# Products of constants in TensorE's planned waits, in a decoder block on eight cores

### What is the reference?

```python
h = modulate(rmsnorm(x, norm1_w), shift1, scale1)      # shift, scale, gate from silu(c) @ w_ada
q, k, v, g, lr, cb, cc, cx, ga, gb = split(h @ w_in)
log_a = log_sigmoid(lr @ w_gate_up + b_gate) / 16
o = gla_chunked(q, k, v, log_a)                        # gated linear attention, 4 heads
y_a = (rmsnorm(o) * silu(g)) @ w_proj_a
y_b = (cb * causal_conv3(cc * cx)) @ w_proj_b
x = x + gate1 * ((sigmoid(ga) * y_a + sigmoid(gb) * y_b) @ w_out)
h2 = modulate(rmsnorm(x, norm2_w), shift2, scale2)
x = x + gate2 * (square(relu(h2 @ w_mlp1)) @ w_mlp2)
return rmsnorm(x, final_norm_w)
```

### Which lines change?

`schedule` now also notes for each operation how long its engine stands idle ahead of it in the model. If that is a TensorE operation (not its first) that overwrites a bank, and the modelled idle time holds at least three products after 1 us is taken off, that many products `ident` x `smask` (128x128 by 128x512, bf16, both constants) are emitted ahead of it. They write the bank that the operation then overwrites, with its first product's `start=True`. The model's cost of a casting load falls from 6.1 to 5.8 us, that of the two uncast loads to 5.2 us.

```diff
-            order.append((i, engs.index(e)))
+            idle = 0.0 if dma is not None else st - free[e]
+            order.append((i, engs.index(e), idle))
...
-        for i, c in order:
+    def emit_all(self, order, fill):
+        for i, c, idle in order:
             engs, fns, reads, writes, dma, _ = self.ops[i]
+            n = int((idle - 1.0) / 0.2155)
+            if engs[c] == "pe" and n > 2 and self.cnt["pe"]:
+                bank = [k for k in writes if k[0] == "bank" and k not in reads]
+                if bank:
+                    self.emit("pe", lambda e, b=bank[0][1], n=n: fill(e, b, n), ["ident", "smask"], bank[0:1], None)
             self.emit(engs[c], fns[c], reads, writes, dma)
...
-  dma=f"w{j % NW}", cost=6.1 * n / 4096)
+  dma=f"w{j % NW}", cost=5.8 * n / 4096)
...
-  in_=W[name][0]), [], dst.k(), dma=sem, cost=6.1)
+  in_=W[name][0]), [], dst.k(), dma=sem, cost=5.2)
...
+        def fill(e, b, n):
+            for _ in range(n):
+                ins = e.matmul(out=psf[b][:, :], lhsT=ident[:, :], rhs=smask[:, :], start=True, stop=True)
+            return ins
```

More of the change, by code:

```diff
@@ L172, in schedule @@
         return order, place
-    def emit_all(self, order):
-        for i, c in order:
+    def emit_all(self, order, fill):
+        for i, c, idle in order:
             engs, fns, reads, writes, dma, _ = self.ops[i]
+            n = int((idle - 1.0) / 0.2155)
[3 more added lines that the diff above has]
+                    self.emit("pe", lambda e, b=bank[0][1], n=n: fill(e, b, n), ["ident", "smask"], bank[0:1], None)
             self.emit(engs[c], fns[c], reads, writes, dma)
@@ L521, in rec_load @@
                 src, dst = W[name][i], wsl[j % NW].t[:, 0:n]
-                P.op("pool", lambda e: e.dma_start(out=dst, in_=src), list(after), [("w", j % NW)], dma=f"w{j % NW}", cost=6.1 * n / 4096)
+                P.op("pool", lambda e: e.dma_start(out=dst, in_=src), list(after), [("w", j % NW)], dma=f"w{j % NW}", cost=5.8 * n / 4096)
             def cast(name):
@@ L568, in record @@
                     P.op("pool", lambda e, dst=dst, name=name: e.dma_start(
-                        out=dst.t[:, :, :].rearrange("p k c -> p (k c)"), in_=W[name][0]), [], dst.k(), dma=sem, cost=6.1)
+                        out=dst.t[:, :, :].rearrange("p k c -> p (k c)"), in_=W[name][0]), [], dst.k(), dma=sem, cost=5.2)
             else:
@@ L1465, in build_nc @@
             record(P, place, first)
-            P.emit_all(order)
+            P.emit_all(order, fill)
             progs.append(P)
```

### Where does the old version spend its time?

One profiled execution on the slowest core, in us unless ns is written; L12 is line 12 of the kernel. 1 busy time (PEld: TensorE's weight loads), 2 busy tenths in 40 slices (PEclk: granted clock), 3 DMA queues, 4 the chain that ended last, 5 costly groups with the idle time before them and its releaser, 6 DMA issues.

```text
span 1277.7 us, 19969 instructions; the slowest of 8 cores (1247.5 to 1277.7 us)
## 1 busy us (share of the span) xinstructions
PE 1219.8 (95%) x7036; PEld 651.3 (51%) x7036; DVE 739.7 (58%) x1230; ACT 403.1 (32%) x943; POOL 97.0 (8%) x150
## 2 busy tenths in 40 slices
PE   1599999999999999999999999999999999999996
PEld 1365665555555555555555545555445545544552
DVE  2547876776666543333333476766656656656885
ACT  2457776421111332111111255421121121122442
POOL 3003433400000000000000000000000000000000
PEclk8699999999999999999999999999999999999998
DMA  8930100533535411111122900032220330033222
GB/s 192 271 104 2 51 2 33 117 59 68 107 59 99 92 34 34 34 33 34 33 40 50 322 3 1 5 79 41 35 58 1 66 66 2 1 66 67 100 99 85
DMA packets 16025, 84.41 MB, mean 66 GB/s; under 512 B 2112, under 2 KB 2208, under 8 KB 10288
## 3 DMA queue, kind: packets, MB, share of 16 engines
q0 software_dynamic: 8784, 58.76, 23.1%
q1 hardware_dynamic: 6992, 24.03, 5.0%
q10 hardware_dynamic: 144, 0.26, 0.1%
HBM read 124.40 MB, written 8.91 MB: 104 GB/s over the span
## 4 chain that ended last, share of the span: by engine, by line
PE 92%; DMA 3%; DVE 2%; issue 1%; POOL 1%; ACT 1%; POOLq 0%; DVEq 0%; ACTq 0%
PE psf L478 90%; DMA wsl_a<-w_ada 2%; PE psf L488 2%; DMA wsl_a<-w_conv 1%; DVE S_a L445 0%; DVE Bt_a L471 0%; DVE tmp_a L430 0%; DVE scb_a L430 0%; POOL xb_a L556 0%; DVE x_a L430 0%; POOL wsl_a L522 0%; DVE hT_a L433 0%; ACT on_a L423 0%; POOL S_bf_a L439 0%; DVE wsl_a L460 0%
## 5 line engine op out<-in xcount | busy, mean ns | idle before, releaser
L478 PE MATMUL psf<-hT_a,wsl_a 128*128 128x384 bf16 (+1 forms) x3520 | 671.5, 347 | 1.1 <-DVE scb_a L430 0.5
L478 PEld LDWEIGHTS psf<-hT_a,wsl_a 128*128 128x128 bf16 x3520 | 343.3, 98 | 299.7 <-issue 5.3
L423 ACT ACTIVATE tmp_a<-psf 128x512 f32<-128x512 f32 (+1 forms) x280 | 149.0, 533 | 547.7 <-PE psf L478 536.1
L478 PE MATMUL psf<-wsl_a,aT_a 128*128 128x512 bf16 (+1 forms) x1096 | 240.0, 380 | 2.3 <-DVE aT_a L430 2.3
L478 PEld LDWEIGHTS psf<-wsl_a,aT_a 128*128 128x128 bf16 x1096 | 107.3, 98 | 130.1 <-issue 5.0
L430 DVE TENSOR_TENSOR aT_a<-tmp_a 128x384 bf16<-128x384 f32 (+1 forms) x160 | 97.0, 611 | 110.8 <-ACT tmp_a L423 106.4
L430 DVE TENSOR_TENSOR tmp_a<-tmp_a,psf 128x384 f32<-128x384 f32 (+1 forms) x80 | 48.6, 607 | 158.0 <-ACT tmp_a L423 158.0
L430 DVE TENSOR_TENSOR x_a<-x_a,tmp_a 128x512 f32<-128x512 f32 x171 | 117.8, 689 | 18.4 <-DVE tmp_a L430 3.7
L430 DVE TENSOR_TENSOR tmp_a<-psf,g2b_a 128x512 f32<-128x512 f32 (+1 forms) x137 | 94.0, 686 | 36.7 <-PE psf L478 36.2
L439 POOL TENSOR_SCALAR S_bf_a<-S_a,dec 128x256 bf16<-128x256 f32 x64 | 59.1, 941 | 140.7 <-DVE S_a L445 140.7
L478 PE MATMUL psf<-cbuT_a,wsl_a 128*128 128x384 bf16 (+1 forms) x320 | 65.4, 347 | 0.0
(11 more groups left out here) (139 smaller groups left out, 840.3 us busy)
## 6 DMA issues: line engine op xcount, KB each, us to landing
wsl_a<-w POOLq DMA_DIRECT2D x16, 1024.0 KB, 9.5
wsl_a<-w_ada POOLq DMA_DIRECT2D x12, 1024.0 KB, 11.1
x_a<-x_cur SPq DMA_DIRECT2D x17, 512.0 KB, 6.2
wsl_a<-w_merge POOLq DMA_DIRECT2D x8, 1024.0 KB, 8.2
out<-x_a SPq DMA_DIRECT2D x16, 512.0 KB, 2.6
wsl_a<-w_conv POOLq DMA_DIRECT2D x8, 768.0 KB, 7.1
xb_a<-x_cur SPq DMA_DIRECT2D x9, 512.0 KB, 4.5
xb_a<-x_cur POOLq DMA_DIRECT2D x8, 512.0 KB, 19.8
```

The lines of the kernel that those rows point to most:

```text
L423: P.op("act", lambda e: e.activation(out=out, in_=in_, func=func, **kw), r, w, cost=0.19 + 0.00083 * size(in_) + (0.2 if "accum_out" in kw ...
L478: ins = e.matmul(out=o, lhsT=l, rhs=rh, start=st, stop=sp_)
```

### How long did it take before?

| | |
|---|---|
| profiled execution | 1279.36 us, span of its slowest core (6) 1277.7 us |
| spans | even cores 1275.8 to 1277.7 us, odd cores 1247.5 to 1250.3 us |
| busy share of the span | TensorE 95%, VectorE 58%, ScalarE 32%, GpSimd 8% |
| TensorE in 300 to 600 us | 300.00 of 300 us, granted clock 1.00 |
| TensorE in 20 to 50 us | 9.23 of 30 us, granted clock 0.70, 0.50, 0.50 in its thirds |
| longest waits of TensorE | first tokens 17.5 us; `w_ada` 12.7 us in 3; cast of k 4.7 us; `h32T` 3.8 us; `aT` 2.3 us |

### What did the forecast say?

TensorE was taken to bound the kernel, saturated from about 60 to 1250 us. 3 us gained at the start plus 0.9 us at the end, less 0.3 us, gave about 3.6 us: 1278.0 us, range 1274.0 to 1281.5.

### Faster or slower?

New time over old: 0.9964, so close to no change.

The changed kernel takes 1276.56 us (median of 6 runs, 1275.99 to 1277.16) against 1281.88 us for the kernel before on the same chip: the ratio is 0.9964, with a 95% interval of 0.9952 to 0.9976. On another chip it was 1275.14 against 1279.12 us, ratio 0.9970 (0.9959 to 0.9981). The ratios leave out runs in which one die was disturbed and the time some per cent longer; the medians hold them, and would be at most 0.3 us lower without them. The gain is about 4 to 5 us, somewhat more than was forecast (3.6 us).

What follows compares the result with a forecast made beforehand.

Steps and rivals of the forecast that it cites:

- the forecast one: At the kernel's two ends: constant products fill TensorE's waits so its clock stays up; about 3.6 us gained in sum.
- That the clock stays up in the first 60 us: Start: fillers in the waits for modulation weights prevent half clock; the low-rank product takes 1.8 us instead of 3.57.
- The 3 us counted for the start: Start: low-rank product saves 1.8 us, gate and k products 2.05 us; 3 of 3.8 us counted, waits being partly filled.
- Half of 1.7 us counted for the end: End: 3.4 us at half clock after a 2.29 us wait, worth 1.7 us; 0.9 us counted, as the planned wait was unknown.
- resume at half clock: End: after waiting 2.29 us for the last squared activations, TensorE starts again at half clock.
- The load costs are changed by little: Steady part: the new load costs differ little from the old; no separate gain or loss was counted for them.
- between 60 and 1250 us the clock could not be improved: Middle: TensorE almost never idle and at full clock, so the change can act only at the two ends.
- 0.3 us off for waits planned in vain: Loss of 0.3 us for planned waits absent from the trace or half-clock fillers; few planned in the steady part.

Runs made afterwards that it cites:

- run 98: No run number: 98 counts products. The run replaced each constant product of the changed kernel by seven of one column; 1293.29 us, ratio 1.0108 to the kernel before.

### Why was the prediction right, and where its sum was not?

The time was right (1276.56 us on one chip, forecast 1278.0, range 1274.0 to 1281.5). The main cause is the forecast one: products of constants, put into TensorE's waits, keep its clock at 2.4 GHz. It is shown best at the end of the kernel. With the constant products alone, in the order of operations of the kernel before, the last stretch of products took 10.54 us on all four even cores, where it had taken 12.23 us on all four, and the kernel took 1276.95 us against 1279.04 (ratio 0.9980, interval 0.9971 to 0.9990). When products of one column stood there instead, the stretch took 11.64 to 12.13 us.

The change has a second part, which the forecast put at nothing: its new load costs put the real operations in another order. With this order alone and no constant products the kernel took 1277.79 us against 1279.04 (ratio 0.9988, interval 0.9979 to 0.9997); with everything it took 1275.14 us against 1279.12 on another chip. So of 4.0 us some 2.7 us are the products' and 1.25 us the new order's, the latter known to about 1.2 us and the former less well.

Means over the four even cores, worked out from the traces of one run of each kernel (us):

| | before | products, old order | new order, no products | changed kernel |
|---|---|---|---|---|
| start of the low-rank product | 41.3 | 44.6 | 41.2 | 43.8 |
| from there to the gate | 8.3 | 6.7 | 7.4 | 5.6 |
| from the gate to the first transpose of k | 15.0 | 13.2 | 15.4 | 13.4 |
| from there to the last w1 products | 1184.2 | 1183.4 | 1182.9 | 1183.1 |
| from those to the last stretch | 5.05 | 5.05 | 5.67 | 5.68 |
| last stretch of products | 12.23 | 10.54 | 10.86 | 10.54 |
| from its end to the end | 10.5 | 10.5 | 11.2 | 11.1 |
| span | 1276.6 | 1273.9 | 1274.5 | 1273.2 |

(Where the record of the first of the eight low-rank products is missing, 0.38 us, the length of one, is taken off its start. The w1 products are those of the MLP's first weight.)

- **That the clock stays up in the first 60 us** was right: 1.00 in 20 to 60 us, where it had been 0.50 in 30 to 50 us, and the low-rank product took 1.89, not 3.57 us. The Trainium skill, page "TensorE: Matmul & The Clock Gate", Part 1, says that the slow clock is what TensorE has when idle, and that activity releases it. The rows of 30 to 60 us agree; before its first product at 17.5 us, however, the idle TensorE is recorded at 1.00.
- **The 3 us counted for the start** (the low-rank product, the gate and the first k products at full instead of half clock) was mis-sized. The first large products did get shorter by what was forecast, but the constant products are emitted by a plan and then run in full, whether or not the chip still waits. Fourteen of them (3.8 us) stand ahead of transposes that could have started at 19.4 us, and 18 ahead of each of three modulation products; together they push the low-rank product from 41.3 to 43.8 us. In the new order the first transpose of k comes at 62.8 us with the products and at 63.9 us without. So their net gain at the start is about 1.1 us, not 3; in the old order it is 0.2 us (64.4 against 64.6 us).
- **Half of 1.7 us counted for the end** (half, because it was not known whether the model would plan a wait there) was too little. The model did plan it: with constant products of 512 columns ahead of it the last stretch took 10.54 us on all four even cores in each of four profiled runs. They cost nothing in the new order, since TensorE waits 2.91 us there anyway. What they gain depends on the order: 1.7 us on every even core in the old one; in the new one, 1.3 to 1.6 us on the cores that lose the clock without them. That was one even core of four without any products, and two of four with the first 50 us' products alone, each time the slowest cores. With the last products alone the time fell from 1277.79 to 1276.29 us (on two chips; the intervals of the two ratios, 0.9988 and 0.9980, overlap). The mechanism was read a little wrong: TensorE did not resume at half clock. On the even cores before, the clock was still 1.00 when the wait ended, and fell about 0.5 to 1.2 us later (core 6: 1.00 in 1255 to 1256 us, 0.58 in 1256 to 1257 us, the wait having ended at 1254.99 us).
- **"The load costs are changed by little"** was the step that failed outright: the forecast took from it that nothing would change between the two ends. The new costs reorder the streams. Seven of the eight casts of the k weights go to ScalarE, which shortens the wait ahead of the gate from 4.73 to 3.70 us. The forecast had also held that between 60 and 1250 us the clock could not be improved; but near 212 us it fell on all four even cores before (0.66 in 215 to 220 us on core 6), and in the new order on none; the long middle part is 1.3 us shorter there (1184.2 against 1182.9 us in the table). That the order is what prevents this fall is not shown: with the products in the old order, at the same waits, it fell on one core of four. The new order gives a part back: a wait of 1.2 us for weights near 831 us, a longer wait ahead of the last stretch (5.05 to 5.67 us in the table) and a longer tail (10.5 to 11.2 us).
- **0.3 us off for waits planned in vain** was about right for the middle only. Just three products were planned there; on core 6 they run for 0.8 us behind a wait of 1.6 us which they could not fill, because they write the very bank whose release TensorE was waiting for. The clock stays up there without them as well. The waits planned in vain at the start, which delay the low-rank product by 2.5 us, were not in this term.

So that the time came out right is in part luck, by errors that cancel: too much for the start (3.0 against 1.1 us), too little for the end (0.9 us, against 1.3 to 1.7 us on a core that would lose the clock), and nothing for the order (1.25 us).

Why the clock falls on one core and not on another at the same wait stays open. Waits of 2.29 us before (four of four even cores fell) and of 2.91 us in the new order (one of four, and two of four in another kernel) do not order themselves by length.

### What carries over to other kernels?

In this kernel, work that keeps TensorE's clock up was worth its place ahead of large products that stand directly on the path, above all at the end, where one core of several that loses the clock can set the time. Count it as work, not as filling: a planned wait that the chip does not have is paid for, here with a delay of 2.5 us at the start, which left 1.1 us of the 3 us expected there. And when a planner's cost is changed along with an edit, run the new order by itself; here it was about a third of the gain.

### What did the runs show of the hardware that was not expected?

- In the new order without constant products, the same wait (2.91 us) left TensorE at 1.00 on three cores and was followed by a fall on the fourth, whose last stretch took 11.82 against 10.54 us. The Trainium skill, page "TensorE: Matmul & The Clock Gate", Part 1, says that the point at which the clock rises varies between runs of one kernel. What varies here is the fall, between the cores of one run.
- Near 212 us, waits of 1.41, 0.47 and 0.41 us were followed by half clock on four of four even cores in the kernel before, and on one of four when the constant products stood at the two ends of the kernel.
- In one run 98 products of one column filled most of the last wait (0.48 to 0.86 us idle on the even cores), and the clock still fell on all four: 11.64 to 12.13 us for the last stretch. With eight products of 512 columns, which left 0.56 us idle, it stayed up on all four, 10.54 us.
- Replacing each constant product by seven of one column (642 products more, 7 x 107 in place of 107; most of them while the loads kept the DMA engines at a share of 0.97 and more) cost 17.6 us of idle time on TensorE (core 2), in pieces of up to 4.8 us, which no wait of the program explains.
- On cores 0 and 2 of the changed kernel's profiled run the granted clock was 0.81, neither of the two levels, between about 60 and 68 us, with TensorE busy throughout (core 0, two stretches of 2 us):

```profile
62.00:64.00 2.00, 2.00 (x17) 1.54 (x17) 0.89 (x2) 0.75 (x2) 0.00 (x0) 0.81 0.98 205
64.00:66.00 2.00, 2.00 (x17) 1.74 (x16) 0.73 (x2) 1.91 (x8) 0.00 (x0) 0.81 0.44 90
```

Cores 4 and 6 had 1.00 there, and core 0 was the slowest of that run.
